# A hybrid decoder step: the prompt's compressed blocks join the samples' steps, and products of the identity stand where TensorE waits

## The chip, the cores and the metric

One core of one Trainium2 chip runs one program. The metric is device time in microseconds (us) of one execution. TensorE is PE in the profile, VectorE is DVE, ScalarE is ACT, GpSimd is POOL, SyncE is SP.

## What is computed

Two decoder layers over 512 prompt tokens and 8 samples of 4 tokens (544 columns), width 1024. Layer 0 mixes tokens with sparse attention, layer 1 with gated linear attention, and a gated MLP with a short convolution follows each. The change touches the first norm and projection, and this part of layer 0:

```python
def _compress(x, pe, w, n_blk):
    b = x.shape[0]
    c = x[:, :(n_blk + 1) * CMP_STRIDE].reshape(b, n_blk + 1, CMP_STRIDE, x.shape[2], x.shape[3])
    first = jnp.einsum('bcjgd,jde->bcge', c + pe[:CMP_STRIDE, None, :], w[:CMP_STRIDE])
    second = jnp.einsum('bcjgd,jde->bcge', c + pe[CMP_STRIDE:, None, :], w[CMP_STRIDE:])
    return first[:, :n_blk] + second[:, 1:]
```

Keys and values are cut into chunks of 16 tokens, and each pair of neighbouring chunks gives one compressed row. The prompt has 31 such rows in each of 4 heads, and so has each sample's cache. Attention then runs over the compressed rows, over selected blocks and over a window.

## The kernel before

Every large product is three products of 16-bit halves (L299 to L301): ScalarE casts a float32 weight block to its high half (`cast_hi`, L272), GpSimd subtracts that from the block to get the rest (`cast_lo`, L283). The program is a row of stages with a barrier of all engines between them, and each engine's order within a stage is written out by hand. Semaphores are cleared at each barrier. The four stages that the change touches come first.

**front** (L737). Five tiles of x (four of 128 tokens, one of 32) arrive by DMA. TensorE transposes each (L790) and ScalarE copies the result to `xT` (L826). ScalarE also squares each tile (L822), then takes a root over all five by Ln and Exp (L829, L831). VectorE spreads a tile's roots over a diagonal (`spread_root`, L847, two buffers), and TensorE's product of the gained tile with that diagonal (L805) is the turned, normalised tile. ScalarE casts it to `hhi` (L834) and VectorE subtracts to `hlo` (L865). The product of tile i waits for `hlo` of tile i-2. Ahead of the first product TensorE turns 44 pieces of the convolution's rows (L796). ScalarE's `cast_hi` of weight blocks 0 and 1 stand behind the casts of tiles 0 and 1. GpSimd's `cast_lo` follow them. Last, 8 small transposes (L811) give the gains, which VectorE copies (L874).

**token_major** (L405) is the projection to queries, keys and values, 10 groups of 256 columns. TensorE begins with `bias.turn` (L377), which waits for `pe_rows`, a DMA that the stage itself issues.

**attention_inputs** (L905) has two parts. `Compression` of the samples runs in 32 steps, 8 for keys and 8 for values of each half of the samples. In step q TensorE turns the chunk of step q+2 (4 transposes, L658, into one of three banks), does what stands beside the step, and multiplies by the tap weights (L676, one product of 512 columns). ScalarE and VectorE each move half of the turned chunk to SBUF (`compress_move`, L690, two copies each). After 8 steps ScalarE moves the second half (`shift`, L698) and VectorE adds (`combine`, L719 and L721 four times, and L728), both right behind the moves of the second next step. Beside steps 16 to 23 one of 8 key heads is turned (L956), cast by ScalarE (L1034) and its rest taken by VectorE (L1066). Beside steps 24 to 31 go heads 0 to 7 of the queries, two to a turn (L964, L1039, L1074). The rest of a head stands on VectorE ahead of the moves of the next step. The prompt's compression then runs as a pipeline of its own: 16 steps of 2 small transposes, 2 moves of 64 columns on each engine and one product of 128 columns, with query heads 8 to 15 beside its first eight.

**attention** (L1163). Head 0 opens it. TensorE scores rows in four pieces (`row_scores`, L1234 and L1236). VectorE takes their maxima (`shifts`, L1470), TensorE turns them (L1241), ScalarE moves them (L1393), and then the scores by key (`key_scores`, L1272 to L1275) can start, with the next head's `row_scores` between them. VectorE copies the prompt's compressed values to `vcx` (L1443), makes `nident` (L1446), and, between the maxima of head 0 and of head 1, subtracts the maxima of the compressed scores (L1476 to L1481), places the compressed values (`place_vc`, L1454, 4 copies) and prepares the samples (`sample_vector_start`). Head 0's product with the values (`attend`, L1311) stands on TensorE behind `cmp_turn` (L1295), which waits for `scale_cmp` (L1500).

Of the kernel before, what the change touches and what calls it, by code (L numbers as in the profile page):

```python
# [15 lines left out]
P = 128  # L16
# [19 lines left out]
KF = F // P  # L36
# [368 lines left out]
def token_major(core, seg, at, cmp, taps, roped, background):  # L405
# [8 lines left out]
    with ExitStack() as own:  # L414
        swap = core.sb("swap", [P, NT, 256], F32, own)
        bias = TapBias(core, cmp, taps, own)
        with core.stage() as block:
# [9 lines left out]
            def _(pe):  # L427
# [21 lines left out]
                def body(i):  # L449
                    for g in range(2):  # L450
# [4 lines left out]
                        for t in range(4):  # L455
# [7 lines left out]
                            if t == 1 and not (type(n) is int and n == 0):  # L463
                                sum_quarters(n - 1, 1 - g)
                        quarters(g)
                bias.turn(pe)
# [162 lines left out]
class Compression:  # L629


    def __init__(self, core, group, cmp, taps, units, parts, tiles, pairs, second):
        self.core, self.cmp, self.taps, self.units, self.parts, self.tiles = core, cmp, taps, units, parts, tiles
        self.steps = len(units) * 16
        self.n = tiles * parts // 2
        self.c = 8 if tiles == 2 else 32
        self.adds = 8 if tiles == 2 else 4
        self.pairs, self.second = pairs, second
        self.turned, self.moved_act, self.moved_dve, self.summed, self.shifted, self.combined, self.biased = (
            core.sig(group + n) for n in ("taps_turned", "taps_moved_act", "taps_moved_dve", "chunks_summed",  # L640
                                          "second_shifted", "blocks_combined", "cmp_biased"))


def compress_tensor(core, c, pe, between, prior=None):

    ps, n = core.ps, c.parts

    def turn(q):
        tile, p0, landed, _, _ = c.units[q // 16]
        kv, j = q // 8 % 2, q % 8  # L650
        if q % 16 == 0:
            for signal, value in landed:
                pe.wait_ge(signal, value)
        pe.wait_ge(c.moved_act, since(2 * (q - DEEP + 1)))
        pe.wait_ge(c.moved_dve, since(2 * (q - DEEP + 1)))
        for w in range(c.tiles):
            for u in range(2):
                last = pe.transpose(ps[:, q % DEEP, (2 * w + u) * n:(2 * w + u + 1) * n],  # L658
                                    tile(kv, w, j)[:, u * P:(u + 1) * P],
                                    core.ident[p0(kv):p0(kv) + n, p0(kv):p0(kv) + n])  # L660
        last.then_inc(c.turned, 1)
    turn(0)
    turn(1)
    for q in range(c.steps):
        if q + 2 < c.steps:
            turn(q + 2)
        between(q)
        kv, j, s = q // 8 % 2, q % 8, q // 8
        if j == 0:
            pe.wait_ge(c.combined, since(c.adds * (s - 1)))  # L670
            if prior and s < 2:
                pe.wait_ge(prior.combined, prior.adds * (prior.steps // 8 - 1 + s))
        pe.wait_ge(c.moved_act, 2 * q + 2)
        pe.wait_ge(c.moved_dve, 2 * q + 2)
        moving = c.pairs[:, q % DEEP, :].rearrange("p (w e r) -> p e w r", w=c.tiles, e=4 * c.c)
        pe.matmul(ps[:, 4 + s % 2, 0:4 * c.n], c.taps.both(kv, j), moving, start=(j == 0), stop=(j == 7)  # L676
                  ).then_inc(c.summed, 1)


def compress_move(core, c, eng, copy, q, par, moved):  # L680
# [3 lines left out]
    r = c.parts // 2 // c.c  # L684
    for h in range(2):
        dst = c.pairs[h * DH:(h + 1) * DH, q % DEEP, :].rearrange(
            "p (wu a c r) -> p wu a c r", a=2, c=c.c, r=r)[:, :, par]
        src = core.ps[par * DH:(par + 1) * DH, q % DEEP, 0:2 * c.tiles * c.parts].rearrange(
            "p (wu c h r) -> p wu c h r", c=c.c, h=2, r=r)[:, :, :, h]
# [3 lines left out]
def compress_scalar(core, c, act, between):  # L693

    def shift(s):
        act.wait_ge(c.summed, 8 * s + 8)
        act.wait_ge(c.combined, since(c.adds * (s - 1)))
        act.copy(c.second[:, s % 2, :], core.ps[DH:P, 4 + s % 2, 0:4 * c.n]).then_inc(c.shifted, 1)  # L698
    for q in range(c.steps):
# [4 lines left out]
    shift(c.steps // 8 - 1)  # L704


def compress_vector(core, c, dve, between):

    def combine(s):
        n, (_, _, _, b0, nb) = c.n, c.units[s // 2]  # L710
        dest = (c.cmp.vcT if s % 2 else c.cmp.kcT)[:, b0:b0 + nb, :]
        dve.wait_ge(c.shifted, s + 1)
        for g in range(KVH):
            one, two = core.ps[0:DH, 4 + s % 2, g * n:(g + 1) * n], c.second[:, s % 2, g * n:(g + 1) * n]
            out = dest[:, :, g * 32:g * 32 + 32]
            if c.tiles == 2:
                one, two = (x.rearrange("p (c b n) -> p b n c", b=nb, n=NPAGE) for x in (one, two))
                out = out.rearrange("p b (n c) -> p b n c", c=8)
                dve.tensor_tensor(out[:, :, :, 0:7], one[:, :, :, 0:7], two[:, :, :, 1:8], ALU.add  # L719
                                  ).then_inc(c.combined, 1)  # L720
                dve.tensor_tensor(out[:, :, 0:NPAGE - 1, 7], one[:, :, 0:NPAGE - 1, 7], two[:, :, 1:NPAGE, 0], ALU.add  # L721
                                  ).then_inc(c.combined, 1)
            else:
                one, two = (x.rearrange("p (b c) -> p b c", c=32) for x in (one, two))
                dve.tensor_tensor(out[:, :, 0:NBLK], one[:, :, 0:NBLK], two[:, :, 1:NBLK + 1], ALU.add
                                  ).then_inc(c.combined, 1)
        dve.wait_ge(c.combined, (s + 1) * c.adds)
# [2578 lines left out]
```

## Time and profile before

| | us |
|---|---|
| median of 3 runs (lowest, highest) | 1660.14 (1657.26, 1660.67) |
| the profiled execution's own time | 1659.97 |
| its span | 1658.10 |
| front | 0 to 41.5 |
| token_major | 41.5 to 170.4 |
| attention_inputs | 170.4 to 264.4 |
| attention, until head 1's scores | 264.4 to 289.4 |
| all the rest | 289.4 to 1658.1 |

The stages are read off the timeline at their barriers. A float32 product leaves two records on TensorE, a transpose one. The column PEclk is the granted clock as a share of full speed; nothing is recorded of it until it first changes, so it reads 1.00 in the front's first 30 us, where the durations have to be asked.

### The profile page before, as it was taken

Reading aid. Unit: us, or ns where it says so; the run is one execution under the profiler, and the core shown is the slowest. Engines: PE = TensorE matmul, PEld = TensorE weight load, DVE = VectorE, ACT = ScalarE, POOL = GpSimd, SP = SyncE. Lnnn points to the kernel's source line nnn. Section 1 sums busy time; section 2 is a strip of 40 time slices with the busy share of each in tenths; the row PEclk is TensorE's granted clock in tenths of the full one; section 3 lists DMA queues with packets and bytes.
Section 4 is the critical chain, followed back from the end, with each engine's and each line's share of the span. In section 5 each row is a group of like instructions: output and inputs, shape, how many; then the busy total and the mean of one; then the engine's idle time right before and its main releaser. Section 6 shows DMA issues by size and latency. Waiting matters only on the chain. (4 is left out here: it accounts for less than half of the span.)

```text
span 1658.1 us, 33553 instructions
## 1 busy us (share of the span) xinstructions
PE 1544.4 (93%) x13252; PEld 1254.3 (76%) x13268; DVE 776.6 (47%) x1317; ACT 590.2 (36%) x1083; POOL 614.0 (37%) x484
## 2 busy tenths in 40 slices
PE   6999977999997899999999979999797999999997
PEld 5788645777776678888888858878585888888886
DVE  4432676566644566443432270355446644443224
ACT  4232452333332343333321243434334433333121
POOL 1542221111113256555553253321334655455330
PEclk9999996999998999999999999999898999999999
DMA  5641805422134213333433113433121333334311
GB/s 163 154 133 45 213 1 177 153 75 80 52 90 115 64 39 115 101 89 89 125 106 88 52 56 80 142 98 127 55 80 48 102 99 91 101 98 123 88 41 55
DMA packets 222905, 157.66 MB, mean 95 GB/s; under 512 B 8714, under 2 KB 217258, under 8 KB 222466
## 3 DMA queue, kind: packets, MB, share of 16 engines
q1 hardware_dynamic: 220172, 148.34, 30.4%
q0 software_dynamic: 2624, 7.79, 2.0%
q8 instruction: 78, 1.28, 0.3%
q14 instruction: 31, 0.25, 0.1%
HBM read 145.41 MB, written 19.02 MB: 99 GB/s over the span
## 5 line engine op out<-in xcount | busy, mean ns | idle before, releaser
L283 POOL TENSOR_TENSOR wlo<-wst,whi 128x1024 bf16<-128x1024 f32 (+1 forms) x180 | 417.0, 2319 | 453.4 <-ACT whi L272 453.2
L299 PE MATMUL ps<-hhi,whi 128*128 128x272 f16 x1742 | 487.4, 280 | 8.6 <-PEq L185 8.6
L300 PE MATMUL ps<-hlo,whi 128*128 128x272 bf16 x1742 | 487.4, 280 | 0.0
L301 PE MATMUL ps<-hhi,wlo 128*128 128x272 f16 x1742 | 487.3, 280 | 0.0
L272 ACT CAST whi<-wst 128x1024 f16<-128x1024 f32 (+1 forms) x180 | 197.0, 1103 | 188.3 <-PE ps L301 171.8
L299 PEld LDWEIGHTS ps<-hhi,whi 128*128 128x128 f16 x1742 | 170.9, 98 | 42.6 <-issue 9.8
L299 PE MATMUL ps<-g_hi,whi 128*128 128x272 f16 x704 | 196.4, 279 | 0.0
L300 PE MATMUL ps<-g_lo,whi 128*128 128x272 bf16 x704 | 196.4, 279 | 0.0
L301 PE MATMUL ps<-g_hi,wlo 128*128 128x272 f16 x704 | 196.4, 279 | 0.0
L300 PEld LDWEIGHTS ps<-hlo,whi 128*128 128x128 f16 x1742 | 170.9, 98 | 33.7
L301 PEld LDWEIGHTS ps<-hhi,wlo 128*128 128x128 bf16 x1742 | 170.9, 98 | 31.9
L2402 DVE SCALAR_TENSOR_TENSOR conv<-gate,taps,conv 128x560 f32<-128x560 f32 x88 | 161.5, 1835 | 11.3 <-DVE conv L2402 3.0
L2398 DVE TENSOR_SCALAR conv<-gate,taps 128x560 f32<-128x560 f32 x44 | 30.4, 692 | 201.3 <-ACT gate L2369 201.3
L299 PE MATMUL ps<-whi,hhi 128*128 128x256 f16 x448 | 123.6, 276 | 0.6 <-POOL wlo L283 0.2
L300 PE MATMUL ps<-wlo,hhi 128*128 128x256 bf16 x448 | 123.5, 276 | 0.0
L301 PE MATMUL ps<-whi,hlo 128*128 128x256 f16 x448 | 123.4, 275 | 0.0
L2452 POOL TENSOR_TENSOR g_lo<-gated,g_hi 128x544 f32 (+1 forms) x44 | 53.5, 1216 | 162.4 <-ACT g_hi L2377 162.4
L1598 POOL TENSOR_TENSOR qkv<-qkv 128x256 f32<-128x256 f32 x32 | 23.2, 724 | 198.5 <-ACT qkv L1410 100.2
L2374 ACT ACTIVATE gelu<-conv 128x560 f32<-128x560 f32 x44 | 29.5, 670 | 169.4 <-DVE conv L2402 169.4
L2007 DVE COPY yT<-ps 128x544 f32<-128x544 f32 x20 | 14.5, 724 | 145.6 <-PE ps L301 145.6
L300 PEld LDWEIGHTS ps<-g_lo,whi 128*128 128x128 f16 x704 | 68.9, 98 | 13.7
L299 PEld LDWEIGHTS ps<-g_hi,whi 128*128 128x128 f16 x704 | 68.9, 98 | 12.8
(427 smaller groups left out, 2539.2 us busy)
## 6 DMA issues: line engine op xcount, KB each, us to landing
wst<-in_ffn_w_up SPq DMA_DIRECT2D x88, 512.0 KB, 3.8
wst<-in_ffn_w_down SPq DMA_DIRECT2D x32, 704.0 KB, 4.7
wst<-in_gla_w_in SPq DMA_DIRECT2D x24, 512.0 KB, 3.8
wst<-in_nsa_w_in SPq DMA_DIRECT2D x20, 512.0 KB, 5.4
out_win_s<-in_state_win_kv SPq DMA_DIRECT2D x8, 1016.0 KB, 16.3
chunks_then_keys<-in_cache_nsa_kv POOLq DMA_DIRECT2D x16, 256.0 KB, 3.8
wst<-in_cache_nsa_kv SPq DMA_DIRECT2D x32, 128.0 KB, 2.2
wst<-in_state_win_kv SPq DMA_DIRECT2D x8, 512.0 KB, 4.4
```

What stands on the lines that cost most here:

```text
L272: act.copy(core.whi[:, k, 0:w], core.wst[:, k, 0:w]).then_inc(core.w_hi, 1)
L283: pool.tensor_tensor(core.wlo[:, k, 0:w], core.wst[:, k, 0:w], core.whi[:, k, 0:w], ALU.subtract).then_inc(core.w_lo, 1)
L299: pe.matmul(out, a_hi, b_hi, start=start and j == 0, stop=False)
L300: pe.matmul(out, a_hi, b_lo, start=False, stop=False)
L301: last = pe.matmul(out, a_lo, b_hi, start=False, stop=stop and j == n - 1)
L1598: pool.tensor_tensor(o, o, part[:, hh % 2, y, :, :], ALU.add).then_inc(parts_added, 1)
L2007: dve.tensor_copy(core.yT[:, m, :].rearrange("p (h c) -> p h c", h=2), core.ps[:, b:b + 2, 0:HALF]).then_inc(y.taken, 1)
L2374: act.activation(ge[:, q, :], cv[:, q, :], ACT.Gelu_apprx_tanh).then_inc(gelu, 1)
L2398: dve.tensor_scalar(cv[:, q, :], gate[:, q, 0:GW - 2], tap(0), tap(3), ALU.mult, ALU.add).then_inc(conv, 1)
L2402: dve.scalar_tensor_tensor(cv[:, q, :], gate[:, q, j:GW - 2 + j], tap(j), cv[:, q, :], ALU.mult, ALU.add).then_inc(conv, 1)
L2452: pool.tensor_tensor(glo[:, m, :], gp[:, q, :], ghi[:, m, :], ALU.subtract).then_inc(g_lo, 1)
```

## The change

Five things are done.

1. **front**: 12 products of the identity (bfloat16, 128x512) into bank 7 behind the first tile's transposes, 8 more behind the last's. The 44 transposes of the convolution's rows go behind the products of tiles 2 and 3, and VectorE's copies of them behind `hlo` of tiles 3 and 4. The two `cast_hi` go ahead of all casts to `hhi`.
2. **token_major**: `bias.turn` goes behind the second tile of the first group.
3. **attention_inputs**: one `Compression` of 36 steps. The prompt is its last four: 8 transposes, moves of 256 columns and 4 products of 128 columns each. A query turn stands beside each of steps 32 to 35, two heads to a step. On VectorE the rests of the key and query heads go one step later, behind the next moves and `combine`; the last two stand behind step 35.
4. **attention**: `vcx` and the placing of the compressed values go to ScalarE. VectorE's `less_max_of_cmp(0)` and `sample_vector_start` go between the maxima of head 1, and sums and scaling behind all of them. The samples' values are turned into bank 6 instead of 3, so `key_scores(0, 1)` no longer waits for `s.vc_moved`, and `attend(0)` does.
5. **attention**: 2, 2 and 4 products of the identity into bank 1 behind `row_scores(0, 0)`, `row_scores(0, 1)` and the samples' transposes.

```diff
@@ token_major, tensor
+                            if t == 1:
+                                if type(n) is int and n == 0:
+                                    bias.turn(pe)
+                                else:
+                                    sum_quarters(n - 1, 1 - g)
                         quarters(g)
-                bias.turn(pe)
@@ compress_tensor, the last four steps
+            kv, j0 = (q - c.steps) // 2, (q - c.steps) % 2 * 4
+            rows = slice(kv * 64, kv * 64 + 64)
+            if q == c.steps:
+                pe.wait_ge(c.chunks_in, 32)
+            for j in range(4):
+                for u in range(2):
+                    last = pe.transpose(ps[:, q % DEEP, (2 * j + u) * 64:(2 * j + u + 1) * 64],
+                                        c.chunks[rows, j0 + j, u * P:(u + 1) * P], core.ident[rows, rows])
...
+            for j in range(4):
+                last = pe.matmul(ps[:, 4 + kv, 0:P], c.taps.both(kv, j0 + j), c.pairs[:, q % DEEP, j * P:(j + 1) * P],
+                                 start=(j0 + j == 0), stop=(j0 + j == 7))
@@ new
+def keep_busy(core, pe, bank, count):
+
+    for _ in range(count):
+        last = pe.matmul(core.ps[:, bank, :].rearrange("p (a c) -> p a c", c=P), core.identb[:, :],
+                         core.identb[:, :].unsqueeze(1).broadcast_to([P, 4, P]), start=True, stop=True)
+    return last
@@ front, tensor
                     last.then_inc(x_turned, 1)
-                pe.wait_ge(x_taken, 4)
-                pe.wait_ge(rows_in, 96)
-                for l in range(2):
+                    if i == 0:
+                        pe.wait_ge(filled, 3)
+                        keep_busy(core, pe, 7, 12)
+                keep_busy(core, pe, 7, 8)
...
                 for i in range(NT):
+                    if i > 2:
+                        pe.wait_ge(x_taken, 4)
+                        pe.wait_ge(rows_in, 96)
+                        turn_conv(i - 3)
@@ front, scalar
+                for k in range(2):
+                    cast_hi(core, act, 0, -1, k, 0)
                 for i in range(NT):
                     act.wait_ge(h_turned, i + 1)
                     act.copy(cols(core.hhi, i), banks(i, 1)).then_inc(h_hi, 1)
-                    if i < 2:
-                        cast_hi(core, act, 0, -1, i, 0)
@@ attention_inputs, vector
-                    elif 16 <= q < 24:
-                        key_rest(q - 16)
-                    elif q >= 24:
-                        rest(q - 24)
...
+                    elif 17 <= q < 25:
+                        key_rest(q - 17)
+                    elif 25 <= q < 33:
+                        rest(q - 25)
+                    elif q >= 33:
+                        for n in range(2):
+                            rest(2 * (q - 29) + n)
+                    if q == 35:
+                        for n in range(2):
+                            rest(14 + n)
@@ attention, tensor
                 row_scores(0, 0)
+                keep_busy(core, pe, 1, 2)
                 row_scores(0, 1)
+                keep_busy(core, pe, 1, 2)
...
                 sample_turn_vc(core, s, pe)
+                keep_busy(core, pe, 1, 4)
@@ attention, vector
                         if n < LAST:
                             shifts(n + 1, i)
-                        if hh == 0 and i == 1:
+                        if n == 0 and i == 0:
+                            less_max_of_cmp(0)
+                        if n == 0 and i == 2:
+                            sample_vector_start(core, s, dve)
+                        if hh == 0 and i == (1 if n else 3):
                             sums_of_cmp(g)
-                        if hh == 0 and i == 2:
+                        if hh == 0 and i == (2 if n else 3):
                             scale_cmp(g)
```

TensorE in the front, before (L790 turns x, L796 the convolution's rows, L805 is the product with the diagonal):

```order
L790 MATMUL ps<-const,qkv 128x128 x32
L790 MATMUL ps<-const,qkv 128x32 x8
L796 MATMUL ps<-const,chunks_then_keys 128x20 x44
L805 MATMUL ps<-root_diagonal,qkv 128x128 x32
L805 MATMUL ps<-root_diagonal,qkv 128x32 x8
L811 MATMUL ps<-const,gains_by_row 128x8 x8
```

And now (the same at L831, L840, L853 and L859; L773 is `keep_busy`):

```order
L831 MATMUL ps<-const,qkv 128x128 x8
L773 MATMUL ps<-identb 128x512 x12
L831 MATMUL ps<-const,qkv 128x128 x24
L831 MATMUL ps<-const,qkv 128x32 x8
L773 MATMUL ps<-identb 128x512 x8
L853 MATMUL ps<-root_diagonal,qkv 128x128 x24
L840 MATMUL ps<-const,chunks_then_keys 128x20 x22
L853 MATMUL ps<-root_diagonal,qkv 128x128 x8
L840 MATMUL ps<-const,chunks_then_keys 128x20 x22
L853 MATMUL ps<-root_diagonal,qkv 128x32 x8
L859 MATMUL ps<-const,gains_by_row 128x8 x8
```

The products of tiles 0 to 2 now come ahead of the convolution's transposes.

VectorE at the end of attention_inputs, before (L690 moves, L1074 the rest of a query head, L725 and L728 the prompt's `combine`):

```order
L1074 TENSOR_TENSOR qkv<-ps,hlo 64x512
L690 COPY tap_pairs<-ps 64x2x32 x4
L725 TENSOR_TENSOR kcT<-ps,second_half 64x31 x4
L728 TENSOR_SCALAR kcT<-kcT,cmp_bias 64x128
L690 COPY tap_pairs<-ps 64x2x32 x12
L725 TENSOR_TENSOR vcT<-ps,second_half 64x31 x4
L728 TENSOR_SCALAR vcT<-vcT,cmp_bias 64x128
```

And now, the moves at L708, the rests at L1113, `combine_prompt` at L755 and L734:

```order
L1113 TENSOR_TENSOR qkv<-ps,hhi 64x512 x2
L708 COPY wlo<-ps 64x8x32 x2
L1113 TENSOR_TENSOR qkv<-ps,hlo 64x512 x2
L708 COPY wlo<-ps 64x8x32 x2
L1113 TENSOR_TENSOR qkv<-ps,hhi 64x512 x2
L1113 TENSOR_TENSOR qkv<-ps,hlo 64x512 x2
L755 TENSOR_TENSOR kcT<-ps,wlo 64x4x31
L734 TENSOR_SCALAR kcT<-kcT,cmp_bias 64x128
```

Sixteen pairs of small moves have become four of larger ones, and the rests of two heads stand together.

VectorE in attention's opening, now (L1509 maxima, L1515 to L1520 the compressed scores, L1836 on the samples' start):

```order
L1509 TENSOR_REDUCE row_max<-ps 128x1 x8
L1515 TENSOR_REDUCE max_cmp<-ps 128x16
L1517 TENSOR_SCALAR max_cmp<-max_cmp 128x16
L1520 TENSOR_TENSOR whi<-ps,max_cmp 128x512
L1509 TENSOR_REDUCE row_max<-ps 128x1 x4
L1836 MEMSET s_sums 128x2
```

Before, six maxima of head 0 stood there ahead of L1476 to L1481; the first two of head 1 are now ahead of them as well.

## Rows read from the trace of the kernel before

**Rows 1.** The page, part 1: busy time and instructions of each engine.
```profile
PE 1544.4 (93%) x13252; PEld 1254.3 (76%) x13268; DVE 776.6 (47%) x1317; ACT 590.2 (36%) x1083; POOL 614.0 (37%) x484
```
**Rows 2.** Busy time by stretch: window, length, engines, PEclk, DMA share, GB/s.
```profile
41.50:170.40 128.90, 124.88 (x1253) 106.79 (x1253) 41.68 (x37) 35.53 (x59) 52.50 (x42) 0.96 0.41 107
170.40:264.40 94.00, 76.48 (x487) 50.98 (x487) 64.40 (x179) 45.77 (x129) 21.43 (x30) 0.86 0.37 95
289.40:1658.10 1368.70, 1296.37 (x11172) 1057.24 (x11187) 635.80 (x1031) 484.18 (x859) 527.38 (x391) 0.98 0.30 88
```
**Rows 3.** Timeline of the front, TensorE: start, length, then idle before and releaser.
```profile
12.64 1.97 PE L790 MATMUL ps<-const,qkv 128*128 128x128 f32 x8 [4.96 <-DMA qkv<-in_x_prompt]
...
20.19 4.88 PE L796 MATMUL ps<-const,chunks_then_keys 20*128 20x20 f32 x44 [0.22 <-ACT xT L826]
25.00 6.58 PE L805 MATMUL ps<-root_diagonal,qkv 128*128 128x128 f32 x32
33.23 2.02 PE L805 MATMUL ps<-root_diagonal,qkv 128*128 128x128 f32 x16 [1.65 <-issue]
```
**Rows 4.** Timeline of the front, the other engines.
```profile
22.96 0.48 DVE L847 TENSOR_SCALAR root_diagonal<-const,root 128x128 f32<-128x128 f32 x2 [1.26 <-ACT root L831]
...
30.92 2.12 POOL L283 TENSOR_TENSOR wlo<-wst,whi 128x1024 bf16<-128x1024 f32 x1 [26.27 <-ACT whi L272]
31.00 2.12 DVE L847 TENSOR_SCALAR root_diagonal<-const,root 128x128 f32<-128x128 f32 x1
...
40.73 0.21 DVE L874 COPY gains<-ps 128x64 f32<-128x64 f32 x1
```
**Rows 5.** Timeline where token_major starts.
```profile
41.82 1.99 ACT L272 CAST whi<-wst 128x1024 f16<-128x1024 f32 x2 [1.47 <-PEq L185]
...
44.07 0.40 PE L299 MATMUL ps<-whi,hhi 128*128 128x256 f16 x1
```
**Rows 6.** Timeline of attention_inputs, steps 15 to 31 and its last instruction.
```profile
200.06 1.02 PE L676 MATMUL ps<-wlo,cmp_w 128*128 128x512 f32 x2
...
201.80 1.02 PE L676 MATMUL ps<-wlo,cmp_w 128*128 128x512 f32 x2
...
204.24 0.33 DVE L719 TENSOR_TENSOR vcT<-ps,wlo 64x112 f32<-64x112 f32 x1
...
206.20 0.68 DVE L1066 TENSOR_TENSOR chunks_then_keys<-ps,chunks_then_keys 64x512 f16<-64x512 f32 x1
206.91 0.89 DVE L690 COPY wlo<-ps 64x256 f32<-64x256 f32 x2
...
236.19 1.10 PE L676 MATMUL ps<-wlo,cmp_w 128*128 128x512 f32 x2 [1.30 <-DVE wlo L690]
...
263.28 0.28 DVE L728 TENSOR_SCALAR vcT<-vcT,cmp_bias 64x128 f32<-64x128 f32 x1
```
**Rows 7.** Busy time by stretch, as in rows 2, where the clock is told apart.
```profile
171.00:174.00 3.00, 2.98 (x13) 2.94 (x14) 1.73 (x5) 1.69 (x5) 1.05 (x2) 0.50 0.57 132
174.25:176.00 1.75, 1.75 (x8) 0.91 (x7) 1.66 (x5) 1.28 (x5) 0.81 (x2) 1.00 1.08 217
242.50:262.50 20.00, 16.44 (x64) 12.23 (x62) 10.82 (x39) 8.77 (x34) 3.65 (x6) 0.50 0.00 1
273.25:279.75 6.50, 5.41 (x26) 3.32 (x26) 4.73 (x18) 2.41 (x4) 0.00 (x0) 0.50 1.33 483
```
**Rows 8.** Timeline of attention's opening.
```profile
270.50 1.29 DVE L1470 TENSOR_REDUCE row_max<-ps 128x1 bf16<-128x512 f32 x2 [0.94 <-PE ps L1236]
271.93 0.38 PE L1241 MATMUL ps<-neg_ident,row_max 128*128 128x128 bf16 x4 [0.63 <-DVE row_max L1470]
...
273.24 1.76 DVE L1454 COPY vc_by_tile<-ps 32x256 f32<-32x256 f32 x4
...
278.38 0.76 DVE L1470 TENSOR_REDUCE row_max<-ps 128x1 bf16<-128x256 f32 x2 [1.55 <-PE ps L1236]
...
282.16 0.60 PE L1295 MATMUL ps<-const,whi 128*128 128x128 f32 x4
```

More of the change, by code:

```diff
@@ L629, with __init__ @@
 class Compression:
[L632 to L633 removed]
+    PROMPT = 4
+    def __init__(self, core, cmp, taps, units, chunks, chunks_in, pairs, second):
+        self.core, self.cmp, self.taps, self.units, self.pairs, self.second = core, cmp, taps, units, pairs, second
+        self.chunks, self.chunks_in = chunks, chunks_in
         self.steps = len(units) * 16
[L635 to L638, printed above, removed]
@@ L663, in compress_tensor @@
     turn(1)
-    for q in range(c.steps):
-        if q + 2 < c.steps:
+    for q in range(c.steps + c.PROMPT):
+        if q + 2 < c.steps + c.PROMPT:
             turn(q + 2)
         between(q)
[L668 to L677, printed above, removed]
+        if q < c.steps:
+            kv, j, s = q // 8 % 2, q % 8, q // 8
+            if j == 0:
+                pe.wait_ge(c.combined, since(8 * (s - 1)))
+            pe.wait_ge(c.moved_act, 2 * q + 2)
+            pe.wait_ge(c.moved_dve, 2 * q + 2)
+            moving = c.pairs[:, q % DEEP, :].rearrange("p (w e r) -> p e w r", w=2, e=32)
+            last = pe.matmul(ps[:, 4 + s % 2, :], c.taps.both(kv, j), moving, start=(j == 0), stop=(j == 7))
+        else:
+            kv, j0 = (q - c.steps) // 2, (q - c.steps) % 2 * 4
+            if j0 == 0:
+                pe.wait_ge(c.combined, 8 * (c.steps // 8 - 1 + kv))
+            pe.wait_ge(c.moved_act, 2 * q + 2)
+            pe.wait_ge(c.moved_dve, 2 * q + 2)
+            for j in range(4):
+                last = pe.matmul(ps[:, 4 + kv, 0:P], c.taps.both(kv, j0 + j), c.pairs[:, q % DEEP, j * P:(j + 1) * P],
+                                 start=(j0 + j == 0), stop=(j0 + j == 7))
+        last.then_inc(c.summed, 1)
 def compress_move(core, c, eng, copy, q, par, moved):
@@ L703, in compress_scalar, with add_bias @@
         between(q)
-    shift(c.steps // 8 - 1)
+    for kv in range(2):
+        shift_prompt(kv)
 def compress_vector(core, c, dve, between):
+    def add_bias(s, dest):
+        dve.tensor_scalar(dest, dest, c.cmp.bias[:, s % 2:s % 2 + 1], None, ALU.add).then_inc(c.biased, 1)
     def combine(s):
-        n, (_, _, _, b0, nb) = c.n, c.units[s // 2]
+        _, _, b0, nb = c.units[s // 2]
         dest = (c.cmp.vcT if s % 2 else c.cmp.kcT)[:, b0:b0 + nb, :]
@@ L713, in combine @@
         for g in range(KVH):
[L714 to L726, printed above, removed]
@@ L727, in combine @@
-        dve.wait_ge(c.combined, (s + 1) * c.adds)
-        dve.tensor_scalar(dest, dest, c.cmp.bias[:, s % 2:s % 2 + 1], None, ALU.add).then_inc(c.biased, 1)
-    for q in range(c.steps):
+            one, two = (x[:, g * P:(g + 1) * P].rearrange("p (c b n) -> p b n c", b=nb, n=NPAGE)
+                        for x in (core.ps[0:DH, 4 + s % 2, :], c.second[:, s % 2, :]))
+            out = dest[:, :, g * 32:g * 32 + 32].rearrange("p b (n c) -> p b n c", c=8)
+            dve.tensor_tensor(out[:, :, :, 0:7], one[:, :, :, 0:7], two[:, :, :, 1:8], ALU.add).then_inc(c.combined, 1)
@@ L730, in compress_vector @@
+    for q in range(c.steps + c.PROMPT):
         compress_move(core, c, dve, dve.tensor_copy, q, 1, c.moved_dve)
@@ L733, in compress_vector @@
         between(q)
-    combine(c.steps // 8 - 1)
+    for kv in range(2):
+        combine_prompt(kv)
+def keep_busy(core, pe, bank, count):
[3 more added lines that the diff above has]
+    return last
 def front(core, at, paged, space):
```

151 lines of the change are left out of this document (76 added, 75 removed).

## The prediction

> **What bounds it now.** I read the page first: TensorE is busy 93% of the span [rows 1]. Then the stages by stretch [rows 2]: in token_major it works 124.9 of 128.9 us, in all that follows 289.4 it works 1296.4 of 1368.7, and nothing of the change lies there. A barrier stands between stages, so what a stage of the change ends earlier, the rest is moved by. In attention_inputs TensorE is busy 76.5 of 94.0 us and VectorE 64.4: neither is full, each waits for the other, and there the order of work decides. Then I read the timeline of the four stages for the wait that ends last. The sum is made against the profiled execution, 1659.97, which is 0.17 us under the median shown.
>
> **The front.** TensorE turns tile 1 in 1.97 us for 8 transposes, 0.24 each [rows 3]; twelve of the same shape fill the stretch 171 to 174 at half clock, 0.23 each [rows 7]. So the front's transposes run at 1.2 GHz. The twelve identity products stand in a wait of 4.96 us for tile 1's DMA; at half clock they fill about 5.1 us (512 columns at 1.2 GHz, the level that rows 7 grant), so they cost nothing if they end by 12.64, at worst some 0.2. If the clock is up then, tiles 1 and 2 are turned about 1 us sooner each. ScalarE's chain of squares and copies is only partly waiting for that: I take 0.2 us from it (0 to 0.5).
>
> The roots are spread at 22.96 to 23.44 [rows 4], but the products with the diagonal start at 25.00, behind 44 transposes of 4.88 us [rows 3]. These move behind tiles 2 and 3. The first products take 0.24 us a record at first (8 transposes' rate of half clock) and 2.02 for 16 records later [rows 3]. With the clock up, tile 0 and 1 are done by 26.5.
>
> The product of tile 2 started at 33.23, because its diagonal, 0.24 us of work in the rows of its two elder brothers, took 2.12 us: 31.00 to 33.12, and GpSimd's rest of a weight block ran from 30.92 to 33.04 [rows 4]. The two end together: while GpSimd subtracts, this form of VectorE's work stands. Now both subtractions start once ScalarE's casts, right behind the roots, are done: about 23.6 to 27.9 with the same 2.12 each. The third diagonal is again held, until 28.0, and tile 2 starts at 28.1, 5.1 us sooner. Behind it come what took 33.23 to 40.94 before, 7.7 us, and now the 44 transposes as well: 4.88 us as measured at half clock, no less than half of that at full clock, and I take 3.9, nearer to what was measured. The end is 28.1 + 7.7 + 3.9 = 39.7 against 40.94: **1.2 us** less (bounds 0 and 3).
>
> **token_major.** Its first product starts at 44.07 [rows 5], 3.13 us after the front's last instruction; ScalarE, which waits for nothing else, is at work 0.88 us after it. The difference, 2.2 us, is `bias.turn`'s wait for the DMA that this stage issues. Moved behind two tiles of products it waits for nothing, and TensorE has no idle time here that would take the gain back. The weight blocks it needs next have the same distance from TensorE's progress as before, 12 us a group. VectorE's mask cast and first rotation are queued behind `bias.place`, and wait some 7 us longer; the first rotation needs group 0's sums, which come later still. **2.2 us** less (1.5 to 2.5; a clock at full level by luck at its start would give up to 1.9 more, and a later rise take as much).
>
> **attention_inputs, steps 16 to 31.** Step 16's product starts at 201.80, step 31's at 236.19: 34.4 us for 15 steps, 2.29 each [rows 6]. TensorE needs 1.74 for a step with a key head (200.06 to 201.80), VectorE 0.71 + 0.92 = 1.63 (206.20 to 206.91, and a pair of moves of 0.89). The rest is a ring: the turn, ScalarE's cast, VectorE's rest, and only then the moves that TensorE's product waits for. With the rests one step later the moves no longer stand in that ring. What is left of waiting is `combine`, 204.24 to 206.20 = 1.96 us on VectorE, twice, behind ScalarE's shift, whose place doesn't change. Written out: steps 18 and 19 come at 207.5 and 209.2 (ScalarE's shift still ends at 203.8), steps 20 to 24 at 1.74 each up to 217.9, step 25 at 219.2. ScalarE's next shift ends at 220.0, combine at 222.0, then a rest and two moves for step 26 at 223.75, and five more at 1.63 bring step 31 to 231.8. That is 4.4 us less.
>
> **Its tail.** From 236.19 to the last instruction's end, 263.56, go 27.4 us [rows 6], 20 of them at half clock [rows 7]: sixteen steps with ring after ring. Now VectorE has behind step 31's product: 2 rests at 0.70, 2 pairs of moves at 0.9, a wait of 1.7 for ScalarE's shift (which stands behind heads 8 and 9), combine 1.96, 8 rests at 0.70, 2 pairs of moves at 0.9 and the prompt's two adds and biases, 1.1. The sum is 1.4 + 1.8 + 1.7 + 1.96 + 5.6 + 1.8 + 1.1 = 15.4, counted from 231.8, less the 0.1 that TensorE needs to take the last moves: end at 247.1. TensorE's part (8 small transposes, a head turn, 4 products, about 2.1 us a step at full clock) is shorter, and even at half clock the last two steps' 8 us fit beside VectorE's. That is 12.0 us less; the stage gives **16.4**.
>
> **The price of the clock there.** Before step 26 TensorE's products now have a pause from about 220.1 to 223.75, and between steps 33 and 34 one of some 4 us. In the trace it fell to half in the prompt's small steps and stayed there for 20 us [rows 7]. If it falls at step 26, two steps need 6.2 us instead of 3.3 until it rises; it rose within 4 us of dense work at 44 to 48 and within 3.1 at 171. I take **1.2 us more** (0 to 4). On whether transposes hold it up: in 171 to 174 TensorE did 12 transposes and then 0.4 us of one product, and the clock was up by 174.25 [rows 7], so here they raised it. The Trainium skill (TensorE: Matmul & The Clock Gate, Part 4: PE-mode transpose) says that transpose mode does not count as busy in the way products do. By that rule the transposes in those pauses, and those between the two sets of identity products in the front, would leave the clock to fall. I go by the row in the sum, and by the rule in a rival.
>
> **attention's opening.** Before, VectorE used the time between head 0's last maximum (ends 271.79) and head 1's to subtract, place and prepare, and stood idle 1.55 us in it; `cmp_turn` started at 282.16 [rows 8], ahead of `attend(0)`. Now it waits from 271.8 for head 1's first scores, which come behind turned maxima, their move and one pair of key scores, about 274.4 at full clock. Then come, by their durations in the same timeline, the maxima 0.49 + 0.76 + 1.02 + 1.29 (1.29 and 0.76 in rows 8), the compressed scores 1.55, the samples' start 1.36, sums 1.31, scaling 0.68, and waits for TensorE of 0.2 = 8.7, so `cmp_turn` starts at 283.1. The placing that left VectorE was 1.76 [rows 8]; the idle wait of 2.6 ahead of it all costs that and 0.9 more. The half clock of 273.25 to 279.75 [rows 7] does not come back as time, since VectorE ends last. The identity products take TensorE 0.9 us twice while VectorE reduces, and 0.9 to 1.7 behind the samples' transposes, where 0.63 us were idle [rows 8]. **0.9 us more** (from 1 less to 3 more, if the four run at half clock).
>
> **Sum.** 1659.97 - 1.2 - 2.2 - 16.4 + 1.2 + 0.9 = **1642.3 us**.
>
> **Rivals.**
> - *The clock falls in the merged steps and in the opening.* For it: the pauses above, and that it fell at 242.5 and 273.25 before. Against: step 31's product at 236.19 still has the full rate (1.10 us as 1.02 at 201.80 [rows 6]) after pauses of over 1 us. Then +3.5 instead of +1.2, and +3 instead of +0.9, and the front gives 0.5 instead of 1.2: 1647.4. The skill's rule on transposes (above) would have it so.
> - *TensorE bound the opening, not VectorE.* If VectorE's work moves into waits that I count as full, or the clock's 6.5 us at half level return as 3 us, the opening is 2 to 3 us shorter than before: 1638.8.
> - *The merged steps don't loosen the ring.* Rests wait for ScalarE's casts at the new place too, as ScalarE's order is unchanged: steps 16 to 31 keep their 2.29 us. Then 4.4 is lost: 1646.7. Against it: a rest has a whole step more to wait.
> - *Slower: TensorE at half clock from step 16 to 35.* Eight key steps at 3.5, four pairs at 6.0 and four prompt steps at 4.1 are 68 us from 201.8, and 1.1 for the adds: an end at 271 against 263.56, so 7.4 slower in place of 16.4 faster: 1664.9 with the other terms. It decides once some 35 us of TensorE's full-clock work run at half. Against it: dense work has raised the clock within 4 us wherever it stands.
>
> **Chances.** The forecast 0.56, the clock's fall 0.20, the shorter opening 0.14, the ring 0.06, slower 0.02, and 0.02 for what I don't see. A measurement of this kernel can tell about 0.2%, 3.3 us, from no change; only the last two reach that bound from below. Faster 0.96, same 0.02, slower 0.02. The range takes in the first four cases, 1637 to 1649.
>
> **What would show it.** Right: token_major's first product within 1 us of ScalarE's first cast; the third diagonal stretched beside GpSimd at about 28; step 31's product some 30 us after step 16's and the stage's end 15 us after that; `cmp_turn` 18 to 19 us after attention's start. Wrong: key steps still at 2.2 us and more, a stage of over 82 us, the front's end at 41, or a granted clock of 0.5 through steps 26 to 35.

## The result, and the profile after it

| | before | after |
|---|---|---|
| median of the runs | 1660.02 us (5 runs, 1656.86 to 1660.67) | 1650.28 us (5 runs, 1649.57 to 1653.72) |
| ratio | | 0.9955, 95% interval 0.9943 to 0.9967 |
| profiled execution, its span | 1659.97, 1658.1 | 1653.72, 1652.0 |

The change is faster by 7.5 us (by the ratio) or 9.7 us (by the medians), about half of the 17.7 forecast, and the time lies above the range. The profiled execution is the longest of the five: where single stretches are compared below, one execution stands against one, and the last 1153 to 1158 us alone differ by up to 5 us from run to run.

Part 1 of the page and the busy time by stretch (columns as in [rows 2]): token_major, attention_inputs, and everything from head 1's key scores.

```profile
PE 1547.2 (94%) x13296; PEld 1257.0 (76%) x13296; DVE 764.8 (46%) x1282; ACT 588.8 (36%) x1064; POOL 612.5 (37%) x484
```
```profile
41.20:169.40 128.20, 125.10 (x1253) 106.87 (x1253) 40.46 (x37) 35.53 (x59) 52.51 (x42) 0.97 0.40 107
169.60:249.00 79.40, 68.76 (x488) 47.42 (x488) 60.14 (x150) 42.71 (x106) 21.63 (x32) 0.91 0.44 112
279.75:1652.00 1372.25, 1299.04 (x11189) 1060.10 (x11186) 633.61 (x1031) 484.48 (x860) 526.05 (x391) 0.98 0.30 87
...
206.50:209.75 3.25, 3.25 (x11) 2.13 (x10) 2.49 (x6) 0.40 (x1) 0.00 (x0) 0.50 0.00 0
240.80:248.00 7.20, 4.61 (x20) 4.34 (x20) 6.84 (x15) 2.23 (x6) 1.75 (x3) 0.50 0.00 0
267.90:281.50 13.60, 13.60 (x65) 12.50 (x64) 2.81 (x7) 1.75 (x3) 0.00 (x0) 0.50 1.01 327
281.75:290.00 8.25, 8.18 (x75) 5.66 (x72) 5.05 (x15) 4.15 (x9) 0.00 (x0) 1.00 0.74 222
```

The compression stage shrank from 94.0 us [rows 2] to 79.4, with nearly the same instructions on TensorE (487 and 488). The last column but two is the granted clock. It is at half in 206.50 to 209.75, behind step 18, in 240.80 to 248.00, the prompt's last steps, and in 267.90 to 281.50, where TensorE is busy for 13.6 us of attention's opening without a gap. That last window is where the forecast went wrong.

The front on TensorE and on VectorE, and where token_major starts, in the timeline (answering to [rows 3 to 5]):

```profile
21.05 3.59 PE L773 MATMUL ps<-identb 128*128 128x512 bf16 x8
24.64 4.27 PE L853 MATMUL ps<-root_diagonal,qkv 128*128 128x128 f32 x32
29.72 2.02 PE L853 MATMUL ps<-root_diagonal,qkv 128*128 128x128 f32 x16 [0.81 <-DVE root_diagonal L895]
```
```profile
28.20 1.23 DVE L913 TENSOR_TENSOR hlo<-ps,hhi 128x1024 bf16<-128x1024 f32 x1 [3.47 <-ACT hhi L884]
29.34 0.28 DVE L895 TENSOR_SCALAR root_diagonal<-const,root 128x128 f32<-128x128 f32 x1
```
```profile
40.97 0.22 DVE L923 COPY gains<-ps 128x64 f32<-128x64 f32 x1 [1.11 <-PE ps L859]
...
42.11 1.99 ACT L272 CAST whi<-wst 128x1024 f16<-128x1024 f32 x2 [3.23 <-PEq L185]
...
42.34 0.37 PE L299 MATMUL ps<-whi,hhi 128*128 128x256 f16 x1 [1.40 <-PEq L185]
```

The diagonal products of two tiles take 4.27 us in place of 6.58, and token_major's first product comes 1.15 us after the front's last instruction in place of 3.13.

attention_inputs, TensorE: steps 16 to 19, 26, 31, and the third product of the prompt (answering to [rows 6]).

```profile
200.26 1.02 PE L685 MATMUL ps<-wlo,cmp_w 128*128 128x512 f32 x2
...
206.03 1.57 PE L685 MATMUL ps<-wlo,cmp_w 128*128 128x512 f32 x2 [2.14 <-DVE wlo L708]
...
209.10 1.44 PE L685 MATMUL ps<-wlo,cmp_w 128*128 128x512 f32 x2
...
223.85 1.10 PE L685 MATMUL ps<-wlo,cmp_w 128*128 128x512 f32 x2 [2.18 <-DVE wlo L708]
...
232.45 1.13 PE L685 MATMUL ps<-wlo,cmp_w 128*128 128x512 f32 x2
...
241.89 2.05 PE L693 MATMUL ps<-wlo,cmp_w 128*128 128x128 f32 x8 [3.44 <-DVE wlo L708]
```

Step 31 comes 32.2 us after step 16 (34.4 before; forecast 30.0), and the stage's last instruction ends at 247.99, 15.5 us later (27.4 before; forecast 15.3). The three waits in brackets are for VectorE's moves, which stand behind `combine` (and, at the third, behind two rests too). Behind the first and the third the products are longer: the clock has fallen.

attention's opening, TensorE (answering to [rows 8]):

```profile
267.70 0.86 PE L1334 MATMUL ps<-const,whi 128*128 128x128 f32 x4 [3.62 <-DVE whi L1539]
268.35 8.63 PE L1350 MATMUL ps<-v_group,chunks_then_keys 128*128 128x65 f32 x40
276.78 0.63 PE L1281 MATMUL ps<-neg_ident,row_max 128*128 128x128 bf16 x4
277.21 2.76 PE L1734 MATMUL ps<-const,wst 128*128 128x128 f32 x12
279.77 0.63 PE L1311 MATMUL ps<-hhi,chunks_then_keys 128*128 128x512 f16 x1
```

VectorE behind it, and the two instructions of TensorE in the kernel before that answer to `attend(0)` and to head 1's first key scores:

```profile
277.02 0.17 DVE L1556 TENSOR_SCALAR coef<-ps 128x8 f32<-128x8 f32 x1 [7.74 <-PE ps L1350]
```
```profile
282.60 4.58 PE L1311 MATMUL ps<-v_group,chunks_then_keys 128*128 128x65 f32 x40
289.45 0.38 PE L1272 MATMUL ps<-hhi,chunks_then_keys 128*128 128x512 f16 x1 [0.73 <-DVE wst L1817]
```

`cmp_turn` starts 18.70 us after the stage's first row scores (17.56 before; 18 to 19 forecast). But TensorE has waited 3.62 us for it, the clock falls, and `attend(0)` takes 8.63 us where it took 4.58 before. From the first row scores to head 1's first key scores it is 30.77 us, and was 24.85: the 5.92 us are 1.14 for `cmp_turn`, 0.21 for its transposes, 4.05 for `attend(0)` and 0.52 behind it. Before, no wait inside the opening was over 1.2 us, and none stood ahead of `cmp_turn`.

### The profile page after: what moved, and what is told of

Its sections match the earlier page's. It is cut to its first block and busy times, and to the rows that moved or that the text cites. A ratio compares the mean times of both kernels' runs of the same rounds, so it can differ in the third digit from the quotient of the medians.

```text
span 1652.0 us, 33523 instructions
## 1 busy us (share of the span) xinstructions
PE 1547.2 (94%) x13296; PEld 1257.0 (76%) x13296; DVE 764.8 (46%) x1282; ACT 588.8 (36%) x1064; POOL 612.5 (37%) x484
## 5 line engine op out<-in xcount | busy, mean ns | idle before, releaser
L2415 ACT ACTIVATE gelu<-conv 128x560 f32<-128x560 f32 x44 | 29.5, 670 | 169.4 <-DVE conv L2443 169.4
L300 PEld LDWEIGHTS ps<-g_lo,whi 128*128 128x128 f16 x704 | 68.9, 98 | 13.6
```

The lines of the kernel that those rows point to most:

```text
L300: pe.matmul(out, a_hi, b_lo, start=False, stop=False)
L2415: act.activation(ge[:, q, :], cv[:, q, :], ACT.Gelu_apprx_tanh).then_inc(gelu, 1)
```

## The experiments

Times are medians; ratios are to the kernel before on the same chip. Twelve kernels ran in three sets of four, each set on another chip, where the kernel before took 1658.12, 1658.36 and 1659.58 us. Gains of a part ("13.1 us faster") are worked out from the ratio; between sets the ratios are the better guide, as the medians of the kernel before differ by up to 1.9 us.

**1. Each part alone.** The kernel before with the hunks of one part only; nothing else edited.

The merged compression (class Compression, its three functions, and attention_inputs):

> The kernel before with the merged compression alone. Theory (the step of 16.4, against which I set 1.2 for the clock, was some 2 to 3 us too large, since TensorE still waits 2.1 us at steps 18 and 26 and 3.4 us at the third prompt product, and the clock falls behind some of these waits): from the stage's first transposes to its last instruction 78 to 81 us (92.5 before), attention itself as before (24.9 us from the row scores to the key scores of n=1), and 1645.5 to 1648. Rival (the merged stage gives less by itself, or what it gives is paid back in attention's opening): 1650 or more.

1645.9 us, ratio 0.9921 (0.9907 to 0.9936), 13.1 us faster. In the traces, first transposes to first row scores 81.1 us (93.6 before), and the opening as before, 24.1 us. So the merge alone is worth more than the whole change. Its trace has the fall at both pauses, and step 31 comes 33.7 us after step 16:

```profile
208.08 1.26 PE L683 MATMUL ps<-wlo,cmp_w 128*128 128x512 f32 x2 [2.15 <-DVE wlo L706]
...
210.84 1.75 PE L683 MATMUL ps<-wlo,cmp_w 128*128 128x512 f32 x2
...
225.91 2.01 PE L683 MATMUL ps<-wlo,cmp_w 128*128 128x512 f32 x2 [2.18 <-DVE wlo L706]
```

The front and `bias.turn`:

> The kernel before with the edits of the front and of token_major alone, the 20 identity products of the front among them. Theory: token_major's first product 1.1 us behind the front's last instruction (3.1 before), nothing else of size: the stage with the first compression transposes begins 0.7 to 2 us earlier and the time is 1658 to 1659.5. My forecast's terms were 1.2 and 2.2 (1656.6). Rival (the front's identity products cost what the reordering gains): 1660 or more.

1656.83 us (11 runs), ratio 0.9988 (0.9978 to 0.9997), 2.0 us faster (the interval is 0.5 to 3.7), and a time below the 1658 to 1659.5 that I expected. The first product of token_major follows the front's last instruction by 1.11 us.

Attention's edits:

> The kernel before with the change's edits of attention alone (the moves between ScalarE and VectorE, the order of VectorE's opening, the identity products there). Theory: the new wait before cmp_turn(0) and the half clock behind it come with these edits, so from the first row scores to the key scores of n=1 it takes 28 to 31 us (24.85 before), and the time is 1662 to 1666, slower than before. Rival (the opening as such is no loss; in the change it is the stage ahead that leaves the clock or the data in another state): 24 to 26 us and 1659 to 1661. My forecast's own term was +0.9.

1664.98 us, ratio 1.0048 (1.0035 to 1.0062), 8.0 us slower (5.8 to 10.3): the only part that loses. Its opening takes 30.1 us, with the rows of the change at other times:

```profile
281.72 0.72 PE L1302 MATMUL ps<-const,whi 128*128 128x128 f32 x4 [3.62 <-DVE whi L1507]
282.23 8.64 PE L1318 MATMUL ps<-v_group,chunks_then_keys 128*128 128x65 f32 x40
```

Together: 13.1 + 2.0 - 8.0 = 7.1 us, against 7.5 for the whole change. Within the intervals the parts add up.

**2. Is it the wait ahead of `cmp_turn(0)`?** Two ways to fill it. First with identity products, ahead of `cmp_turn(0)`:

```diff
+                    if n == 0:
+                        keep_busy(core, pe, 0, 14)
                     if hh == 0:
                         cmp_turn(g)
```

> The changed kernel with 14 more identity products (about 3 us) ahead of cmp_turn(0), in the 3.6 us in which TensorE waits for the scaling. Theory: the transposes of the probabilities start as late as now (18.7 us after attention's start), but attend(0) takes about 4.6 us in place of 8.6, the work up to the key scores of n=1 is 5 us shorter, and the time is about 1645. Rival 1 (the half clock there is paid back later, or attention is bound elsewhere): the opening is shorter, the time still 1649 to 1651. Rival 2 (the clock falls for another reason): attend(0) stays at 8 us or more, and the time at 1650.

1643.71 us, ratio 0.9917 (0.9903 to 0.993). `cmp_turn` is nearly as late as without the edit (18.0 us, 18.7 in the change), `attend(0)` takes 4.58 us, and head 1's key scores come after 25.3 us:

```profile
264.40 3.19 PE L773 MATMUL ps<-identb 128*128 128x512 bf16 x14
268.09 0.66 PE L1334 MATMUL ps<-const,whi 128*128 128x128 f32 x4 [0.51 <-DVE whi L1541]
268.59 4.58 PE L1350 MATMUL ps<-v_group,chunks_then_keys 128*128 128x65 f32 x40
```

This edit adds only work that no one needs, and gives 6.3 us by the ratios and 6.6 by the medians, 5.4 of it in this stretch of the trace: 4.05 for `attend(0)` at full clock, the rest around it. The wait itself is filled and not shortened, so it is the clock that gives this. Then with work that is needed anyway:

```diff
-                    if hh == 0:
+                    if hh == 0 and n:
                         cmp_turn(g)
 ...
                     attend(n)
+                    if n == 0:
+                        cmp_turn(0)
```

> The changed kernel with attend(0) ahead of cmp_turn(0), so that TensorE has the 4.6 us of attend(0) to do in the wait for the scaling. Theory: no idle time of 3.6 us, no half clock in attend(0); from the row scores' start to the key scores of n=1 about 22 us (30.8 now), and a time of 1641 to 1643. Rival 1 (the gain is paid back later in attention, by ScalarE or VectorE which then are the bound): 1646 to 1650. Rival 2 (the loss has nothing to do with that wait): 1650.

1641.86 us, ratio 0.9899 (0.9884 to 0.9915): head 1's key scores after 23.1 us, and neither the wait nor the half clock behind it is left:

```profile
266.24 4.65 PE L1350 MATMUL ps<-v_group,chunks_then_keys 128*128 128x65 f32 x40 [0.22 <-issue]
270.72 0.60 PE L1334 MATMUL ps<-const,whi 128*128 128x128 f32 x4
```

The saving of 7.6 us in the opening arrived whole: none of it was paid back in attention (from the first row scores to the last `attend`'s start 245.3 us in the change, 236.8 here).

**3. What brings the clock back?** The identity products behind the wait, where the clock has fallen:

```diff
+                    if n == 0:
+                        keep_busy(core, pe, 0, 10)
                     attend(n)
```

> The changed kernel with 10 identity products of 512 columns between cmp_turn(0) and attend(0), that is behind the wait of 3.6 us, where the clock has already fallen. What raises it again is the question: in the change 13.7 us of attend(0)'s products of 65 columns and of transposes stood at half. Theory (wide products raise the clock and narrow ones don't): the 10 products take about 4 us, attend(0) behind them 4.6 to 5 us in place of 8.6, n=1's key scores come 2 to 4 us earlier than 30.8, and the time is 1647 to 1649.5. Rival (any dense work raises it after the same time, or a fall lasts a fixed time of some 14 us): attend(0) is at half as now, and the time 1653 to 1655.

1647.46 us, ratio 0.9929 (0.9914 to 0.9944). Timeline, and busy time by stretch:

```profile
271.09 3.41 PE L773 MATMUL ps<-identb 128*128 128x512 bf16 x10
274.34 4.58 PE L1350 MATMUL ps<-v_group,chunks_then_keys 128*128 128x65 f32 x40
```
```profile
270.25:273.25 3.00, 3.00 (x10) 1.56 (x11) 1.11 (x2) 0.00 (x0) 0.00 (x0) 0.50 1.00 347
273.50:281.00 7.50, 6.95 (x61) 6.33 (x59) 1.83 (x5) 1.52 (x3) 0.00 (x0) 1.00 1.02 322
```

The same `attend(0)` runs at full clock once it has been preceded by some 3 us of these products, while in the change, begun at half, it ran at half to its end. It did so in all five executions that left the wait and put nothing behind it: there the half clock lasted 10.2 us in one and 13.7 in four, and here 3.4. So a fall here has no fixed length, and being busy did not by itself end it. The products cost 3.3 us and `attend(0)` gives 4 back; with the transposes behind it key scores of head 1 come after 29.45 us and not 30.77. That is 1.3 us earlier, less than the 2 to 4 that I expected, though the time lies in the range expected.

**4. The pauses at steps 18 and 26.** `combine(s)` dealt out, two additions a step (it is now given the groups to add, and the bias goes with the last of them):

```diff
-        if q % 8 == 1 and q > 8:
-            combine(q // 8 - 1)
+        if q > 8 and q % 8 in (1, 2, 3, 4) and q < c.steps:
+            combine(q // 8 - 1, [q % 8 - 1])
+        elif q == c.steps + 1:
+            combine(q // 8 - 1)
```

> The changed kernel with VectorE's nine instructions of combine(s) dealt out over four steps (two additions a step, the bias with the last) in place of all in one step. Theory (TensorE's waits of 2.1 us at steps 18 and 26 are for VectorE's move behind the combination, and the half clock behind them comes from them): both waits are gone, step 31 comes 27 to 28 us after step 16 (32.2 now, 29.3 of it forecast), the stage is 4 to 6 us shorter, and the time 1645 to 1647. Rival (the wait is for ScalarE's shift, or TensorE is late by something else): under 1 us shorter, 1650.

1647.52 us, ratio 0.9932 (0.9917 to 0.9947). TensorE's waits are at most 0.95 us, and the clock doesn't fall between steps 16 and 31. But the step that I expected after 27 to 28 us comes after 30.6: VectorE stood idle 2.73 us in front of its first addition, for ScalarE's shift, and an addition in each step makes that step 2.1 us for VectorE. The gain is 1.6 us against this stretch of the change, and 3.0 against the same stretch of the merged compression alone; the time is just above the 1645 to 1647 expected.

Both helpful edits, and then the same with the parts at steps 2 to 5, when the shift has landed (`q % 8 in (2, 3, 4, 5)`, `[q % 8 - 2]`):

> The changed kernel with both edits that helped alone: attend(0) ahead of cmp_turn(0) (8.4 us by the medians alone), and combine(s) dealt out over four steps (2.8 us alone). Theory: they act in different stages and add up, 1638.5 to 1640.5; the compression stage takes 77 us and the opening 23 us. Rival (half of what the second gave was the clock's state handed to the next stage, which the first already mends): 1641 to 1642.

> The same, but the four parts of combine(s) stand at steps 2 to 5 of the next sum and not at 1 to 4. VectorE sat idle for 2.7 us at step 17, waiting for ScalarE's shift; a step later the shift is there. Theory: VectorE doesn't wait in front of its first addition, no wait of TensorE over 0.7 us between steps 16 and 25, the stage is 1 to 3 us shorter than 77, and the time 1637 to 1639. Rival (VectorE's own work of 2.1 us a step bounds these steps, and a wait moved gives nothing): as the kernel above, within 0.5 us.

1638.78 us, ratio 0.988 (0.9866 to 0.9894), and 1640.06 us, ratio 0.9878 (0.9862 to 0.9895). They add up, and both beat the kernel before and the change. Their order stays open, and the second's 1637 to 1639 was missed. In the traces the later place is right: step 31 comes 28.1 us after step 16 (30.65 with the earlier one), and the stage is 3 us shorter. That is lost again behind attention, where neither edit changes anything:

```profile
487.00:582.00 95.00, 77.20 (x563) 60.80 (x562) 50.39 (x80) 34.96 (x67) 37.37 (x28) 0.91 0.30 84
```
```profile
484.60:579.60 95.00, 77.23 (x538) 59.78 (x537) 51.94 (x80) 35.19 (x67) 37.70 (x28) 0.87 0.30 84
```

The first is the earlier place, the second the later one: same stage, a granted clock of 0.91 and 0.87. From the last `attend`'s start on, one took 1152.9 us and the other 1158.2 (the change 1157.7, the kernel before 1155.0).

**5. What the identity products are worth.**

> The changed kernel without its 28 identity products, so that the rest of the change stands alone. Theory (the missing gain was lost in attention's opening, where TensorE waits for VectorE's scaling of the compressed probabilities and then works at the half clock): the wait stays, since it is VectorE's; the front's diagonal products and the opening's first scores are at half, attend(0) is at half too, and the time is within 2 us of the change's 1650.3, on the slower side (1650 to 1652). Rival 1 (the identity products themselves cost: the front's last 8 stand ahead of the diagonal products, the opening's 8 ahead of the shifts): 1647 to 1649, with the front's end some 1.5 us earlier. Rival 2 (they were worth their full price): 1653 or more.

1651.28 us, ratio 0.9954 (0.994 to 0.9968): nothing that can be told from the change's 0.9955. Then with the wait filled by `attend(0)`:

> The changed kernel with attend(0) ahead of cmp_turn(0) and without any of the 28 identity products. With the wait filled by real work, what are the products worth? Theory (they gave little in the change because the clock was lost again in the wait of 3.6 us, 1651.3 without against 1650.3 with them; where it is no longer lost they keep the opening at full clock): without them 1643.5 to 1646, 2 to 4 us over the 1641.9 with them. Rival (they are worth nothing in the opening, whose limit is VectorE's chain): 1641 to 1643.

1643.73 us, ratio 0.9908 (0.9891 to 0.9925) against 0.9899 (0.9884 to 0.9915) with them: not told apart either. The time lies in the 1643.5 to 1646 that I expected; the reason that I gave for it is not what the traces show. In the front, from the roots' end to the end of the gains' copy: 18.3 us without them, 16.6 to 17.8 in nine executions with them. In the opening, from the first row scores to head 1's key scores: with `attend(0)` first 22.2 us without them and 23.1 with them, so there they lose a microsecond where I expected them to keep the clock up. With the wait left in it is 31.2 without them and 30.2 to 30.9 with them. The front gains 0.5 to 1.7 us by them, but the order of before took 16.4 to 18.0 us there without any.

**6. The ring.**

```diff
-                    elif 17 <= q < 25:
-                        key_rest(q - 17)
-                    elif 25 <= q < 33:
-                        rest(q - 25)
+                    elif 16 <= q < 24:
+                        key_rest(q - 16)
+                    elif 24 <= q < 32:
+                        rest(q - 24)
```

(and the pairs at `q >= 32` a step earlier).

> The changed kernel with the subtractions of the rests back in the step in which their bank is cast (key_rest(q-16), rest(q-24), and the pairs at q-28), in place of a step later. My forecast's 4.4 us for the steps 16 to 31 rested on this loosened ring. Theory (the ring was the limit of those steps): step 31 comes 34 to 35 us after step 16 (32.2 in the change), and the time is 1652 to 1654. Rival (the three banks are enough, and VectorE's load or the combination is the limit): under 1 us longer, 1650 to 1651.

Step 31 comes 35.2 us after step 16, and the products wait again for VectorE's moves:

```profile
203.36 1.10 PE L685 MATMUL ps<-wlo,cmp_w 128*128 128x512 f32 x2 [0.66 <-DVE wlo L708]
...
206.95 1.10 PE L685 MATMUL ps<-wlo,cmp_w 128*128 128x512 f32 x2 [1.62 <-DVE wlo L708]
```

So the mechanism is there. It is worth 3.0 us in this stretch against the change's trace, and 1.5 against the five other executions with the change's order, in which step 31 comes 33.6 or 33.7 us after step 16. The time, 1651.09 us, ratio 0.9951 (0.9938 to 0.9964), can't be told from the change's: the theory holds for the trace, its number for the time does not.

## Why the prediction missed

- **The front, 1.2 less, and token_major, 2.2 less.** 3.4 forecast, 2.0 measured for the two. The wait behind `bias.turn` went as forecast (3.13 to 1.15 us). The front's own part, from the roots to its end, fell by 1.0 us (18.0 to 17.0) in the change; the old form took 18.0, 18.0 and 16.4 us in three executions. Its end was at 41.19, what I had named as a sign of being wrong: the roots were there at 24.22 and not 22.93, as tile 1 had landed 1.0 us later. Over the executions the roots' end lies between 22.6 and 24.2, as much as the term. One detail was wrong: the third diagonal wasn't stretched at 28; it waited behind a subtraction for ScalarE's cast of tile 0 until 29.34 and then took 0.28 us, as GpSimd ended at 29.5.
- **attention_inputs, 16.4 less, and its clock, 1.2 more.** 15.2 forecast, 13.1 measured. The tail's 15.4 us were measured as 15.5. What was too large is the 4.4 of steps 16 to 31: it was 2.2 in the trace of the change and of one more of the seven executions with this order, and 0.7 in the other five, since **the price of the clock there** was 1.2 for one possible fall, and it fell behind the pause of 2.14 us at step 18, to which I had given none, and in those five at both steps. My rival had the price at 3.5; against the bare 16.4 the part alone gave 3.3 less.
- **attention's opening, 0.9 more.** This is the step that failed. The term was 5.9 us in the trace up to head 1's key scores, 6.8 up to the last `attend` (238.5 to 245.3 us from the first row scores), and 8.0 by the ratio of that part alone. The working got VectorE's chain right (`cmp_turn` after 18.7 us, 18.5 forecast) and stopped there. It said that the half clock of 273.25 to 279.75 does not come back as time, since VectorE ends last. But VectorE ends last only up to `cmp_turn`; from there TensorE bounds the opening, and behind head 1's last scores the forecast itself had put 1.29 + 1.31 + 0.68 = 3.3 us of VectorE's work ahead of `cmp_turn`, with 0.6 us for TensorE to do. That made the wait of 3.62 us, which the trace of before has nowhere in the opening, and it stands ahead of `cmp_turn` and `attend(0)`, where 12.1 us of TensorE's own work at half clock followed (267.70 to 279.77) and VectorE waited 7.74 us for it.
- **The rule of thumb beside it.** I wrote, against the slower rival, that dense work has raised the clock within 4 us wherever it stands. The working of the opening holds no half clock for `attend(0)` at all: its bound of 3 is for four identity products at half. The trace of the change has 13.6 us of busy TensorE at 0.50. The trace of before held the same warning [rows 7]: 20 us at half in the prompt's small steps, 16.44 of them busy. I also took from the stretch of 171 to 174, nearly all transposes and at full clock behind it, that transposes raise the clock. None of the twelve kernels tests transposes alone, so that stays open.
- **The rivals.** The first, the clock's fall in the merged steps and in the opening, to which I gave 0.20, is what happened, and its 1647.4 is nearest; its 3 for the opening was still too small. The shorter opening (1638.8) is ruled out by experiment 1. The ring was loosened (experiment 6). TensorE at half clock through steps 16 to 35 did not come.
- **The range** ended at 1649, for it let the opening lose 3 us at most. With the parts as measured alone, 1659.97 - 2.0 - 13.1 + 8.0 = 1652.9; the median is 1650.28 and the profiled execution 1653.72. Between the two traces the first row scores come 15.6 us earlier (forecast 18.6), attention up to the last `attend` takes 6.8 us more (forecast 0.9), and all behind it, which the change does not touch, 2.7 us more.

The Trainium skill (TensorE: Matmul & The Clock Gate, Part 1: The HAM clock gate) says that the clock drops after idle time and returns when TensorE has been busy for a while. The first half agrees with the wait of 3.62 us and the 0.50 behind it. By the second, `attend(0)` should have been only partly at half; here it was at half throughout, for 8.63 us, and the measurement decides.

## What to carry to other kernels

When an edit makes or moves a wait, follow the waiting engine past the point where its wait ends: price what it does next at the clock it will have then, not at the clock of the old trace. The half clock behind a wait of 3.6 us on TensorE cost more than the wait here, 5.4 us in the trace and some 6 in the time, and it was best cured by putting in it the next piece of real work that depends on nothing late. Measure each part of a compound change alone: here one part lost 8 of the 15 us that the others gained, and the sum looked like a modest gain.

## What I had not expected of the hardware

- TensorE stayed at half clock for 13.6 us in which it had no idle time (the 20 products of `attend(0)`, 4 turned maxima, 12 transposes, the first key scores), and was back at full by 281.75. With ten identity products ahead of it the same `attend(0)` ran at 4.58 us and not at 8.63. What distinguishes the two kinds of work (operand type, columns, weight loads) was not tried apart.
- Whether the clock falls in a pause differs from place to place and run to run. At 2.1 to 2.2 us it fell at step 18 in all seven executions with the change's order, and at step 26 in five of them, but not in the change. Behind the 3.44 us ahead of the prompt's third product, that product took 2.05 us in the change and in the other one of the two that kept the clock at step 26, and 1.13 to 1.21, about the full rate, in the five. Behind the 3.62 us ahead of `cmp_turn(0)` `attend(0)` was at half in all five kernels that left the wait and put nothing behind it.
- From the first row scores to the last `attend`'s start attention repeats to about 1 us (236.3 to 236.8 in the three kernels with `attend(0)` first and identity products, 243.9 to 245.3 in the four that keep the wait and have the merged compression), while what follows it, the same in all kernels, varies between 1152.9 and 1158.2. A difference of 3 us can hide in that.
